# Branch merge in half-width steps with two sets of PSUM banks

## The edit

A new outer loop `th` goes over the two halves of the token tiles, and inside it the three branches are done for two tiles. A counter alternates between two bank sets: gates in banks 0 and 1 with branches in 4 and 5, then gates in 2 and 3 with branches in 6 and 7. Each of two tiles has its own `tmp` buffer, as before. The weights of the slot are gone through twice per chunk, once per half.

```diff
--- before.py
+++ after.py
@@ -739,38 +739,48 @@
             def mk_(k, t):
                 return ("mg", tag, k, t)

+            p4_state = [0]
+
             def p4(c):
                 def fn(s):
                     slot = k8(ring[:, s, :])
                     if c == 0:
                         alloc(64 * K1, 96 * K1, [mk_(k, t) for k in range(KD) for t in range(NT)])
                     br_rng = ((0, 4), (4, 6), (6, 8))
-                    for b in range(3):
-                        for k in range(KD):
-                            for t in range(NT):
-                                MM(ps[t][:], slot[:, k, b * 128:(b + 1) * 128], hT2[:, k, tsl(t)], k == 0, k == KD - 1,
-                                   ring_keys(s) + [h2k(k, t)], [("ps", t)])
-                        k0, k1 = br_rng[b]
-                        for k in range(k0, k1):
-                            for t in range(NT):
-                                src = brA[:, k, tsl(t)] if k < 4 else brBC[:, k - 4, tsl(t)]
-                                MM(ps[4 + t][:], slot[:, k, 384:512], src, k == k0, k == k1 - 1,
-                                   ring_keys(s) + [brk(k, t)], [("ps", 4 + t)])
-                        for t in range(NT):
-                            ti = t % 2
-                            ACT(tmp[:, ti, :], ps[t][:], AF.Sigmoid, [("ps", t)], [("tmp", ti)])
-                            acc = rstd[:, tsl(t)]
-                            if b == 0:
-                                TT_(acc, ps[4 + t][:], tmp[:, ti, :], ALU.mult, [("ps", 4 + t), ("tmp", ti)],
-                                    [("rstd", t)])
-                            else:
-                                TT_(tmp[:, ti, :], ps[4 + t][:], tmp[:, ti, :], ALU.mult,
-                                    [("ps", 4 + t), ("tmp", ti)], [("tmp", ti)])
-                                if b == 1:
-                                    TT_(acc, acc, tmp[:, ti, :], ALU.add, [("rstd", t), ("tmp", ti)], [("rstd", t)])
+                    for th in range(2):
+                        for b in range(3):
+                            st_ = p4_state[0] % 2
+                            p4_state[0] += 1
+                            tiles = (2 * th, 2 * th + 1)
+                            for k in range(KD):
+                                for tt, t in enumerate(tiles):
+                                    gb = 2 * st_ + tt
+                                    MM(ps[gb][:], slot[:, k, b * 128:(b + 1) * 128], hT2[:, k, tsl(t)], k == 0, k == KD - 1,
+                                       ring_keys(s) + [h2k(k, t)], [("ps", gb)])
+                            k0, k1 = br_rng[b]
+                            for k in range(k0, k1):
+                                for tt, t in enumerate(tiles):
+                                    bb = 4 + 2 * st_ + tt
+                                    src = brA[:, k, tsl(t)] if k < 4 else brBC[:, k - 4, tsl(t)]
+                                    MM(ps[bb][:], slot[:, k, 384:512], src, k == k0, k == k1 - 1,
+                                       ring_keys(s) + [brk(k, t)], [("ps", bb)])
+                            for tt, t in enumerate(tiles):
+                                gb = 2 * st_ + tt
+                                bb = 4 + 2 * st_ + tt
+                                ti = tt
+                                ACT(tmp[:, ti, :], ps[gb][:], AF.Sigmoid, [("ps", gb)], [("tmp", ti)])
+                                acc = rstd[:, tsl(t)]
+                                if b == 0:
+                                    TT_(acc, ps[bb][:], tmp[:, ti, :], ALU.mult, [("ps", bb), ("tmp", ti)],
+                                        [("rstd", t)])
                                 else:
-                                    TT_(merged[:, c, tsl(t)], acc, tmp[:, ti, :], ALU.add,
-                                        [("rstd", t), ("tmp", ti)], [mk_(c, t)])
+                                    TT_(tmp[:, ti, :], ps[bb][:], tmp[:, ti, :], ALU.mult,
+                                        [("ps", bb), ("tmp", ti)], [("tmp", ti)])
+                                    if b == 1:
+                                        TT_(acc, acc, tmp[:, ti, :], ALU.add, [("rstd", t), ("tmp", ti)], [("rstd", t)])
+                                    else:
+                                        TT_(merged[:, c, tsl(t)], acc, tmp[:, ti, :], ALU.add,
+                                            [("rstd", t), ("tmp", ti)], [mk_(c, t)])
                 pieces = []
                 for b in range(3):
                     pieces.append((lambda sl, b=b: k8(sl)[:, :, b * 128:(b + 1) * 128],
```

## The computation

```python
def hybrid_layer(x, c, ...):                     # x (8, 2048, 1024), run for 2 layers
    h = rmsnorm(x, g_mix_pre) * (1.0 + scale_m[:, None]) + shift_m[:, None]
    z = h @ w_in                                 # w_in: 1024 x 5640
    q, k, v, fl, pu, ch, cb, cc, gl = jnp.split(z, cuts, axis=-1)   # gl: 3 x 1024 columns
    br_a = forgetting_attention(...)             # 512 wide
    br_b = pool_mixer(pu, w_pool, pool_scale)    # 256 wide
    br_c = short_conv(ch, cb, cc, conv_w)        # 256 wide
    gates = jax.nn.sigmoid(gl).reshape(b, s, N_BRANCH, d)
    merged = gates[:, :, 0] * (br_a @ wa) + gates[:, :, 1] * (br_b @ wb) + gates[:, :, 2] * (br_c @ wc)
    y = merged @ w_out
    x = x + gate_m[:, None] * rmsnorm(y, g_mix_post)
    ...                                          # MLP: square(relu(h2 @ w_ff1)) @ w_ff2, normed, gated, added
```

## Where the time went without the edit

| what | value |
|---|---|
| three timed runs, median | 3264.52 us (3167.48 to 3412.34) |
| the profiled execution, time | 3166.38 us |
| its span, slowest core | 3164.8 us |
| PE (TensorE) busy | 2490.9 us, 79% |
| DVE (VectorE) busy | 1165.4 us, 37% |
| ACT (ScalarE) busy | 1040.7 us, 33% |
| PE idle before matmuls of `W` and `ring`, whole span | 166.9 us, of which 92.3 us until an ACT write of `tmp` |
| chain that ended last, shares | PE 71%, DVE 16%, ACT 7%, issue 4%, DMA 2% |

### One profiled run, no edit

The page is one execution under the profiler, slowest core; times in us unless marked ns, Lnnn a source line. Parts: engine busy times, 40 slices in busy tenths (PEclk is TensorE's granted clock), DMA queues, the critical chain, the costliest instruction groups (busy, mean ns, idle before and its releaser), DMA issues.

```text
span 3164.8 us, 33405 instructions; the slowest of 8 cores (3138.0 to 3164.8 us)
## 1 busy us (share of the span) xinstructions
PE 2490.9 (79%) x11204; PEld 1011.6 (32%) x11204; DVE 1165.4 (37%) x1532; ACT 1040.7 (33%) x1787; POOL 191.8 (6%) x194
## 2 busy tenths in 40 slices
PE   1559999638888769959984999946888858995996
PEld 0223332213333224414431433312333313441442
DVE  0322544463333453043124355564333363205303
ACT  1503665402111342043126177731111144205301
POOL 1000000000000000100100000000000000010010
PEclk9976886679999779969985999967989968996997
DMA  9064432022321116724850210011222212773583
GB/s 204 2 96 58 74 54 27 1 27 21 33 27 27 27 27 81 76 31 67 80 67 1 27 14 1 1 14 14 27 27 27 33 21 41 80 80 77 71 79 67
DMA packets 290628, 143.12 MB, mean 45 GB/s; under 512 B 219424, under 2 KB 287392, under 8 KB 289440
## 3 DMA queue, kind: packets, MB, share of 16 engines
q0 software_dynamic: 286432, 123.91, 33.3%
q1 hardware_dynamic: 4032, 17.09, 1.7%
HBM read 256.49 MB, written 8.39 MB: 84 GB/s over the span
## 4 chain that ended last, share of the span: by engine, by line
PE 71%; DVE 16%; ACT 7%; issue 4%; DMA 2%; DVEq 0%; ACTq 0%; POOLq 0%
PE ps L233 71%; DVE tmp L244 6%; DVE x_sb L255 3%; ACT W L241 3%; DVE W L244 2%; DMA ring<-w_ada 2%; ACT tmp L241 2%; DVE tmp L265 2%; ACT sq L241 1%; DVE W L255 1%; DVE rstd L244 1%; DVE W L248 1%; ACT rstd L241 1%; DMA ring<-w_in 1%; DVEq L143 0%
## 5 line engine op out<-in xcount | busy, mean ns | idle before, releaser
L233 PE MATMUL ps<-W,ring 128*128 128x512 bf16 x7680 | 1749.2, 390 | 166.9 <-ACT tmp L241 92.3
L233 PEld LDWEIGHTS ps<-W,ring 128*128 128x128 bf16 x7680 | 761.9, 100 | 1150.9 <-issue 307.4
L241 ACT ACTIVATE tmp<-ps 128x512 f32<-128x512 f32 x448 | 248.1, 595 | 762.7 <-PE ps L233 614.4
L241 ACT ACTIVATE W<-ps,W 128x512 bf16<-128x512 f32 (+3 forms) x640 | 354.5, 623 | 187.5 <-PE ps L233 183.8
L233 PE MATMUL ps<-W 64*128 64x512 bf16 (+7 forms) x1280 | 386.4, 399 | 21.4 <-DVE W L244 19.7
L241 ACT ACTIVATE W<-ps 128x512 f32<-128x512 f32 (+2 forms) x160 | 83.3, 553 | 808.8 <-PE ps L233 801.9
L233 PE MATMUL ps<-sq,ones_bf 128*128 128x512 bf16 x256 | 137.6, 560 | 243.4 <-ACT sq L241 241.0
L265 DVE RECIPROCAL tmp<-ps 64x512 f32<-64x512 f32 x64 | 214.6, 3353 | 240.1 <-PE ps L233 240.0
L259 DVE COPY W<-ps 128x512 f32<-128x512 f32 x96 | 63.4, 688 | 598.7 <-PE ps L233 598.7
L244 DVE TENSOR_TENSOR W<-tmp 128x512 bf16<-128x512 f32 x256 | 165.8, 689 | 275.8 <-ACT tmp L241 275.5
L233 PEld LDWEIGHTS ps<-W 64*128 64x128 bf16 (+1 forms) x1280 | 103.5, 102 | 256.8 <-issue 218.3
(11 more groups left out here) (59 smaller groups left out, 837.7 us busy)
## 6 DMA issues: line engine op xcount, KB each, us to landing
ring<-w_ff POOLq DMA_DIRECT2D x64, 1024.0 KB, 10.1
ring<-w_ada POOLq DMA_DIRECT2D x24, 1024.0 KB, 12.2
ring<-w_in POOLq DMA_DIRECT2D x64, 256.0 KB, 6.4
x_sb<-xT SPq DMA_DIRECT2D x8, 1024.0 KB, 23.5
outT<-x_sb SPq DMA_DIRECT2D x16, 512.0 KB, 5.7
ring<-w_in POOLq DMA_DIRECT2D x6, 1024.0 KB, 11.3
ring<-w_branch POOLq DMA_DIRECT2D x16, 256.0 KB, 7.6
ring<-w_out POOLq DMA_DIRECT2D x4, 1024.0 KB, 9.0
```

The lines of the kernel that those rows point to most:

```text
L233: P.op("pe", lambda e: e.matmul(out, lhsT=lhsT, rhs=rhs, start=start, stop=stop), reads, writes)
L241: P.op("act", lambda e: e.activation(out=out, in_=in_, func=func, **kw), reads, writes)
```

## Measured

New time over old: 0.9499, so faster.

The changed kernel took 3043.88 us in the median of ten runs (3006.69 to 3406.33), against 3200.59 us for ten runs of the kernel before; the ratio is 0.9499, 95% interval 0.9443 to 0.9555.

What follows compares the result with a forecast made beforehand. The prediction took TensorE, held in the merge phase by the emptying of its PSUM banks, as the bound: 72 us a layer, 144 over two, from 3,166 gives 3,022, taken as 3,030 us, range 3,000 to 3,120.

Steps and rivals of the forecast that it cites:

- What bounds the phase: Branch-merge phase: TensorE waits for sigmoids that wait for a `tmp` buffer VectorE has yet to free; 45.9 us idle in one layer.
- That nearly no wait would remain: Merge steps: emptying of some 3 us is over before the banks are wanted again, a step of 5.1 or 4.3 us later.
- the 8 us that the forecast kept back for waits that may remain: Whole kernel: the sum gave 3,022 us, and 3,030 was taken since some waits may remain.
- That the clock would recover: Merge phase: matmuls at 214 ns instead of 255 ns after the longest stall, low clock (0.93 against 1.00) only at the start.
- The size of the term: Merge phase of one layer: from 294 us to 222 us, a gain of 72 us a layer.
- The rest of the kernel as unchanged: Outside the merge phases: no gain or loss counted, 3,166 us less only the 144 us of the two layers.
- The rival: Merge phase: twice as many, half as long steps each still wait for their evacuation, time 3,166 us; chance of within 2% 0.05.
- the sum of 144 us: Merge phases of both layers together: 72 us gained in each, 144 us in all.

## Afterwards

### Why the prediction was right

The main cause of the gain: the sigmoids that free the gate banks had to wait for VectorE, because four token tiles shared two sigmoid buffers. That chain kept TensorE idle for 46 us in each of the two merge phases, and its granted clock was 0.91 in a stretch where it was 1.00 in the kernels without these stalls. The change cuts the chain, since the two buffers now serve a step of two tiles, one each, where four tiles had to share them, and besides hides what is left of it behind a second set of PSUM banks. On one core (core 5, used below where no other is named) the merge and the output projection behind it took 356.1 us in layer 0 before and 278.6 us after. Either is nearly enough. With four buffers in the old order, no second bank set and no halves, the kernel took 0.958 of the time of before (0.953 to 0.963), against 0.950 (0.944 to 0.956) for the change, and the merge ran as long as with the change, 278.4 against 278.6 us together with the output projection. With half-width steps, two bank sets and one buffer it took 0.954. With neither a second set nor a second buffer, half-width steps cost 1.025 of the time of before.

Point by point:

- *What bounds the phase.* The forecast was that TensorE waits for sigmoids that wait for a buffer. Right, and shown by the runs. Which half of the change brings the gain depends on which comes first. In half-width steps with one bank set and one shared buffer the merge and output projection took 387.4 us; a buffer for each tile alone brought them to 287.6, a second bank set alone to 280.8, both to 278.6. More banks are thus enough, but not needed.
- *That nearly no wait would remain.* Right: the idle time of the merge matmuls behind sigmoids went from 46 us a layer to 0, so the 8 us that the forecast kept back for waits that may remain were not needed. The emptying of a step was put at 3 us against 4.3 to 5.1 us of matmuls; the trace has the sigmoid at 595 ns and VectorE's operations at 687 ns, as before.
- *That the clock would recover.* Right: 0.91 granted before and 1.00 after, on the same core in the same stretch. Of the 77.5 us that layer 0 gained, 45.8 are idle time. The other 31.7 stand in no row of waits and are found only by dividing a block's time by its matmuls: by estimate some 8 us are the ends of 47 blocks, 0.38 us for a matmul that has none behind it against 0.21 in a dense row, and some 24 us are matmuls at the lower clock. That the slow matmuls follow the longest stall, as the forecast put it, does not hold: behind waits of 1.41 and 1.02 us 39 matmuls took 220 ns each, and behind 1.41 and 0.96 us 47 took 255 ns each. The Trainium skill, "TensorE: Matmul & The Clock Gate", Part 1, describes an array clock that is gated to half rate after idleness. The rows here, 255 ns a matmul behind some stalls and 214 ns in dense stretches, agree in direction; why some stalls were followed by slow matmuls and others not stays open.
- *The size of the term.* 72 us a layer was forecast; 77.5 and 79.6 us were measured on core 5. It was too small because the sum ended at the first matmul behind the last stall, and so left out that this stall slows the output projection's matmuls too (about 2 us: 253 took 56.45 us, against some 54 at the dense pace), and because layer 0 of one core, core 2, stood for all: merge and output projection took 352.2 us there before, against 356.1 on core 5, and 358 in layer 1 on every core.
- *The rest of the kernel as unchanged.* This did not hold. On core 5 about 22 of the 157 us were lost elsewhere, 17 of them from the MLP of layer 0 to the attention of layer 1, whose instructions are the same. The granted clock in the attention of layer 1 was 0.84 after and 0.88 before. It is not a price of the faster merge: the kernel with one buffer and one bank set, whose merge is slower than before, took 1141 to 1155 us there on its cores, the kernel before 1127 to 1144, the changed one 1134 to 1151 on the four cores of core 5's die. The kernel with the old order and four buffers shows a like spread between the cores of one execution, 1129 to 1152 us. What decides it stays open.
- *The rival* was that half-width steps would each wait again and give nothing. It needs one bank set and one buffer at once; then there were 174 us of such waits, and the kernel was slower than before.

The two misses point opposite ways, 13 us more from the merge and 22 us less elsewhere, so that the sum of 144 us stands beside 135 us measured on core 5. That the total came so near is in part luck.

The Trainium skill, "Perfetto Trace Analysis", section "Optimizing Tensor Performance", advises to rotate independent groups through different PSUM banks so that their evacuation overlaps the next matmuls. The runs agree that it works (merge and output projection took 281 us in half-width steps with rotation and a shared buffer, 387 without rotation), and show that it wasn't needed where the evacuation ran freely (278.4 us without it).

### What to carry to other kernels

When matmuls wait for a bank, follow the wait one step further: what held the reader of that bank? Here it was a small SBUF buffer between ScalarE and VectorE, and a buffer for each tile did as much as the new loop order (0.958 against 0.950 of the time of before, with intervals that overlap). And price a recurring stall by matmuls per microsecond in the stretch, not by idle time alone: of the 77.5 us gained in layer 0, some three tenths were the lower clock and a tenth the ends of the blocks (estimates from the rows).

### What the hardware showed that was not expected

The granted clock does not follow idle time in a simple way. In the kernel with one bank set and one buffer TensorE was busy for only 132 of 180 us, and the clock was 0.96; in the kernel before it was busy for 154 of the same 180 us, and the clock was 0.91; more idle time came with the higher clock. Behind waits of equal length, 2.09 and 2.05 us, twenty matmuls of the first of these kernels took 6.16 us in one step and 4.51 us in another.
